# A gMLP beginning in tiles of 256 tokens, with separate buffers for the first four value blocks

### Which function is being tuned?

```python
def rmsnorm(x, g):
    xf = x.astype(jnp.float32)
    y = xf * lax.rsqrt(jnp.mean(xf * xf, axis=-1, keepdims=True) + EPS)
    return (y * g.astype(jnp.float32)).astype(x.dtype)

def gmlp_mixer(h, w_in, v_norm_g, w_s, b_s, w_out):
    z = jax.nn.gelu(h @ w_in)
    u, v = jnp.split(z, 2, axis=-1)
    v = rmsnorm(v, v_norm_g)
    pos_chunk = jnp.arange(128) // 64
    w = jnp.where((pos_chunk[:, None] >= pos_chunk[None, :])[None], w_s, 0)
    v = v.reshape(B, S // 128, 128, 8, 128)
    s = jnp.einsum('gij,bnjgc->bnigc', w, v) + b_s.T[None, None, :, :, None]
    return (u * s.reshape(B, S, 1024)) @ w_out

h = h + gmlp_mixer(rmsnorm(h, a_norm_g[0]), ...)
```

### What was edited?

U of tile 0 is made alone, slice by slice of the weights (`pe_U_first`), into a buffer `u0` of its own; U of tile 1 is an ordinary `pe_U`. The gelus of value blocks 0 to 3 and their norms write four buffers each (`v4`, `vn4`). The begin lists of all engines now hold tile 1 too: U of tile 2 stands before S 0 and before S 1, T 2 before the spatial transposes. A one-column Square (which brings the table load with it) is placed at the start of ScalarE's list, the first input load goes ahead of the gain's, and the powers of the input norms follow all issues of the value weights. The tile loops of all five engines start at 2 (one is shown).

```diff
@@ -171,6 +171,9 @@
         self.prod = [c.at(198656 + 2048 * a, [8, 128], BF16) for a in range(2)]
         self.xo = c.at(202752, [1024], BF16)
         self.bs128 = c.at(204800, [8, 128], BF16)
+        self.vn4 = [c.at(16384 + 2048 * a, [1024], BF16) for a in range(4)]
+        self.v4 = [c.at(24576 + 4096 * a, [1024], F32) for a in range(4)]
+        self.u0 = c.at(40960, [8, 256], F32)
         self.wsf = c.at(49152, [8, 128], F32)
         self.wsb = c.at(53248, [8, 128], BF16)
         self.identf = c.at(55296, [128], F32)
@@ -211,21 +212,41 @@
         self.s_res = c.sem("a_res")
         self.s_xo = c.sem("a_xo")
 
+    def v_at(self, n):
+        return self.v4[n] if n < 4 else self.v_sb
+
+    def vn_at(self, n):
+        return self.vn4[n] if n < 4 else self.vn[n % 2]
+
+    def u_at(self, i):
+        return self.u0 if i == 0 else self.u_sb[:, i % 2, :, :]
+
 
 
     def pe_begin(self, e):
 
+
         self.pe_T(e, 0)
+        self.pe_U_first(e)
         self.pe_T(e, 1)
-        self.core.turns += 2
-        self.pe_U_wide(e)
+        self.pe_U(e, 1, 0)
+        self.pe_U(e, 1, 1)
         self.pe_V_wide(e)
+        self.pe_T(e, 2)
         self.pe_wsT(e)
+        self.pe_U(e, 2, 0)
         self.pe_S(e, 0)
+        self.pe_U(e, 2, 1)
         self.pe_S(e, 1)
         self.pe_O(e, 0)
-        self.pe_T(e, 2)
+        self.pe_S(e, 2)
         self.pe_O(e, 1)
+        self.pe_S(e, 3)
+        self.pe_V(e, 4)
+        self.pe_O(e, 2)
+        self.pe_V(e, 5)
+        self.pe_T(e, 3)
+        self.pe_O(e, 3)
 
     def pe_tile(self, e, i):
         self.pe_U(e, i + 1, 0)
@@ -248,28 +269,26 @@
             e.wait_ge(self.s_xn, n + 1)
             self.core.pe_transposes(e, self.xn[n % 2], b + s).then_inc(self.s_T, 1)
 
-    def pe_U_wide(self, e):
-        c = self.core
-        for f in range(4):
-            c.pe_take_unit(e, ("aUw", f), ("uw", self.s_uw), 2 * f + 2)
-        e.wait_ge(self.s_hnT, 4)
+    def pe_U_first(self, e):
+        c = self.core
+        b = [c.pe_take_unit(e, ("aU0", q), ("u", self.s_u), q + 1) for q in range(4)]
+        e.wait_ge(self.s_hnT, 2)
         for k in range(8):
-            e.wait_ge(self.core.s_win[k], 16)
+            e.wait_ge(c.s_win[k], 16)
             for f in range(8):
-                ins = e.matmul(c.bank(f), lhsT=self.Wu[:, k, f * 128:(f + 1) * 128],
-                               rhs=self.hnT[:, k, :, :].rearrange("p a b -> p (a b)"), start=(k == 0), stop=(k == 7))
-                if k == 7:
-                    ins.then_inc(self.s_Uw, 1)
+                ins = e.matmul(c.bank(b[f // 2] + f % 2, 256), lhsT=self.Wu[:, k, f * 128:(f + 1) * 128],
+                               rhs=self.hnT[:, k, 0, :], start=(k == 0), stop=(k == 7))
+                if k == 7 and f % 2:
+                    ins.then_inc(self.s_U, 1)
 
     def pe_V_wide(self, e):
         c = self.core
-        for n in range(4):
-            c.pe_take_unit(e, ("aV", n), ("v", self.s_v), n + 1)
+        b = [c.pe_take_unit(e, ("aV", n), ("v", self.s_v), n + 1) for n in range(4)]
         for k in range(8):
             e.wait_ge(self.s_wv[k], 16)
             for n in range(4):
                 for half in range(2):
-                    ins = e.matmul(c.bank(2 * n + half), lhsT=self.hnT[:, k, n // 2, (n % 2) * 128:(n % 2) * 128 + 128],
+                    ins = e.matmul(c.bank(b[n] + half), lhsT=self.hnT[:, k, n // 2, (n % 2) * 128:(n % 2) * 128 + 128],
                                    rhs=self.Wv[:, k, half * 512:(half + 1) * 512], start=(k == 0), stop=(k == 7))
                 if k == 7:
                     ins.then_inc(self.s_V, 1)
@@ -285,7 +304,7 @@
 
     def pe_U(self, e, i, part):
         c = self.core
-        b = c.pe_take_unit(e, ("aU", i, part), ("u", self.s_u), 2 * (i - 2) + part + 1)
+        b = c.pe_take_unit(e, ("aU", i, part), ("u", self.s_u), 2 * i + part + 3)
         e.wait_ge(self.s_hnT, 2 * i + 2)
         for q in range(4):
             f = 4 * part + q
@@ -312,7 +331,7 @@
             e.wait_ge(self.s_wsT, 3)
             e.wait_ge(self.s_bs, 6)
         e.wait_ge(self.s_vn, n + 1)
-        vn = self.vn[n % 2]
+        vn = self.vn_at(n)
         for g in range(8):
             out = c.ps[:, b * 512 + g * 128: b * 512 + (g + 1) * 128]
             e.matmul(out, lhsT=vn[:, g * 128:(g + 1) * 128], rhs=self.wsT[:, g, :], start=True, stop=False)
@@ -334,23 +353,34 @@
 
 
     def act_begin(self, e):
+        e.wait_ge(self.core.const_sem, 2)
+        e.activation(out=self.norm.st[:, 3, 3:4], in_=self.identf[:, 0:1], func=AF.Square)
         for n in range(4):
             self.act_sq_in(e, n)
-        for f in range(8):
-            e.wait_ge(self.s_Uw, f + 1)
-            e.activation(out=self.u_sb[:, :, f, :], in_=self.core.bank(f).rearrange("p (a b) -> p a b", a=2, b=256),
-                         func=AF.Gelu_apprx_tanh).then_inc(self.s_uw, 1)
+        self.act_gelu_u_first(e)
+        self.act_gelu_u(e, 1, 0)
+        self.act_gelu_u(e, 1, 1)
+        self.act_sq_in(e, 4)
+        self.act_sq_in(e, 5)
         self.act_gelu_v(e, 0)
+        self.act_gelu_v(e, 1)
+        self.act_gelu_v(e, 2)
         self.act_sq_v(e, 0)
-        self.act_gelu_v(e, 1)
+        self.act_gelu_v(e, 3)
         self.act_sq_v(e, 1)
-        self.act_gelu_v(e, 2)
+        self.act_gelu_u(e, 2, 0)
         self.act_sq_v(e, 2)
-        self.act_sq_in(e, 4)
-        self.act_gelu_v(e, 3)
         self.act_sq_v(e, 3)
-        self.act_sq_in(e, 5)
+        self.act_gelu_u(e, 2, 1)
         self.act_sq_out(e, 0)
+        self.act_sq_out(e, 1)
+        self.act_gelu_v(e, 4)
+        self.act_sq_v(e, 4)
+        self.act_sq_in(e, 6)
+        self.act_sq_in(e, 7)
+        self.act_sq_out(e, 2)
+        self.act_gelu_v(e, 5)
+        self.act_sq_v(e, 5)
 
     def act_tile(self, e, i):
         self.act_sq_out(e, 2 * i - 1)
@@ -372,26 +402,34 @@
             e.wait_ge(self.s_T, n - 1)
         self.norm.act_square(e, n, self.hin[n % 6], self.xn[n % 2])
 
+    def act_gelu_u_first(self, e):
+        for q in range(4):
+            b = self.core.place[("aU0", q)]
+            e.wait_ge(self.s_U, q + 1)
+            e.activation(out=self.u0[:, 2 * q:2 * q + 2, :], in_=self.core.ps[:, b * 512:(b + 2) * 512].rearrange(
+                "p (a b) -> p a b", a=2, b=512)[:, :, 0:256], func=AF.Gelu_apprx_tanh).then_inc(self.s_u, 1)
+
     def act_gelu_u(self, e, i, part):
         b = self.core.place[("aU", i, part)]
-        e.wait_ge(self.s_U, 2 * (i - 2) + part + 1)
-        e.wait_ge(self.s_prod, 2 * i - 2)
-        e.activation(out=self.u_sb[:, i % 2, 4 * part:4 * part + 4, :].rearrange("p a b -> p (a b)"),
+        e.wait_ge(self.s_U, 2 * i + part + 3)
+        if i >= 3:
+            e.wait_ge(self.s_prod, 2 * i - 2)
+        e.activation(out=self.u_at(i)[:, 4 * part:4 * part + 4, :].rearrange("p a b -> p (a b)"),
                      in_=self.core.ps[:, b * 512: b * 512 + 1024], func=AF.Gelu_apprx_tanh).then_inc(self.s_u, 1)
 
     def act_gelu_v(self, e, n):
         b = self.core.place[("aV", n)]
         e.wait_ge(self.s_V, n + 1)
-        if n >= 1:
+        if n >= 5:
             e.wait_ge(self.s_vn, n)
-        e.activation(out=self.v_sb, in_=self.core.ps[:, b * 512: b * 512 + 1024],
+        e.activation(out=self.v_at(n), in_=self.core.ps[:, b * 512: b * 512 + 1024],
                      func=AF.Gelu_apprx_tanh).then_inc(self.s_v, 1)
 
     def act_sq_v(self, e, n):
         e.wait_ge(self.s_v, n + 1)
-        if n >= 2:
+        if n >= 6:
             e.wait_ge(self.s_S, n - 1)
-        self.vnorm.act_square(e, n, self.v_sb, self.vn[n % 2])
+        self.vnorm.act_square(e, n, self.v_at(n), self.vn_at(n))
 
     def act_sq_out(self, e, n):
         e.wait_ge(self.s_res, n + 1)
@@ -409,28 +447,40 @@
         self.dve_xn(e, 0)
         self.dve_xn(e, 1)
         self.dve_hnT(e, 0)
+        self.dve_hnT(e, 1)
         self.dve_xn(e, 2)
-        self.dve_hnT(e, 1)
         self.dve_xn(e, 3)
         self.dve_hnT(e, 2)
         self.dve_hnT(e, 3)
         self.dve_spatial(e)
+        self.dve_xn(e, 4)
+        self.dve_xn(e, 5)
         e.wait_ge(self.s_gv, 16)
-        self.dve_vn(e, 0)
-        self.dve_vn(e, 1)
-        self.dve_wsT(e)
-        self.dve_prod(e, 0)
-        self.dve_xn(e, 4)
-        self.dve_prod(e, 1)
-        self.dve_vn(e, 2)
-        self.dve_res(e, 0)
-        self.dve_xn(e, 5)
         self.dve_hnT(e, 4)
         self.dve_hnT(e, 5)
-        e.wait_ge(c.s_cw, 64)
+        self.dve_vn(e, 0)
+        self.dve_wsT(e)
+        self.dve_vn(e, 1)
+        self.dve_vn(e, 2)
+        self.dve_prod(e, 0)
+        self.dve_vn(e, 3)
+        self.dve_prod(e, 1)
+        self.dve_res(e, 0)
+        self.dve_prod(e, 2)
+        e.wait_ge(self.core.s_cw, 64)
         self.dve_xo(e, 0)
-        self.dve_vn(e, 3)
         self.dve_res(e, 1)
+        self.dve_prod(e, 3)
+        self.dve_xo(e, 1)
+        self.dve_vn(e, 4)
+        self.dve_xn(e, 6)
+        self.dve_res(e, 2)
```

(47 more changed lines are left out.)

### What did one profiled run look like?

How to read it: one execution, slowest core, us unless ns; L and a number is a source line. 1 busy time by engine, 2 the same in 40 slices (tenths; PEclk the granted TensorE clock), 3 DMA queues, 4 the chain that set the end, 5 groups by cost and what they waited for, 6 DMA issues and landing times.

```text
span 3045.1 us, 51197 instructions; the slowest of 8 cores (3015.5 to 3045.1 us)
## 1 busy us (share of the span) xinstructions
PE 2869.3 (94%) x17864; PEld 1481.9 (49%) x17864; DVE 1944.2 (64%) x3041; ACT 1355.0 (44%) x2440; POOL 710.3 (23%) x899
## 2 busy tenths in 40 slices
PE   5999997988999999999999999989999999999998
PEld 2566653433344444343666666654444444444443
DVE  2555556576695686866455555557596695685875
ACT  2344445233353453434366646665353353453442
POOL 2222234132232332322000000003232232322322
PEclk9999999999999999999999999999999999999999
DMA  8455599596344343043544444444402012012011
GB/s 155 118 133 132 133 156 128 120 112 135 90 77 113 78 92 106 1 166 118 112 112 112 112 112 112 112 153 164 147 8 70 22 49 70 15 56 70 1 56 42
DMA packets 286641, 294.49 MB, mean 97 GB/s; under 512 B 174898, under 2 KB 221234, under 8 KB 284084
## 3 DMA queue, kind: packets, MB, share of 16 engines
q1 hardware_dynamic: 225156, 224.63, 27.3%
q0 software_dynamic: 61232, 66.59, 14.3%
HBM read 197.85 MB, written 126.35 MB: 106 GB/s over the span
## 4 chain that ended last, share of the span: by engine, by line
PE 66%; DVE 16%; issue 10%; DMA 4%; ACT 2%; POOL 1%; SPq 1%; DVEq 0%; ACTq 0%; POOLq 0%
PE ps L716 20%; PE ps L699 15%; DVE big L792 8%; DVE big L798 6%; PE ps L1047 4%; PE ps L1007 4%; PE ps L1022 4%; PE ps L1034 4%; PE ps L330 4%; PE ps L293 3%; PE ps L304 3%; PE ps L1093 2%; PE ps L1070 2%; DVE big L795 1%; DMA big<-f_w_down 1%
## 5 line engine op out<-in xcount | busy, mean ns | idle before, releaser
L699 PE MATMUL ps<-big 128*128 128x512 bf16 x5632 | 1235.0, 380 | 23.1 <-DVE big L798 8.1
L699 PEld LDWEIGHTS ps<-big 128*128 128x128 bf16 x5632 | 547.4, 98 | 706.0 <-issue 61.9
L716 PE MATMUL ps<-big 128*128 128x512 bf16 x2816 | 636.6, 390 | 80.7 <-DVE big L798 36.3
L841 POOL TENSOR_TENSOR big<-big 128x512 bf16<-128x512 f32 x352 | 448.6, 1274 | 827.3 <-ACT big L749 818.8
L795 DVE SCALAR_TENSOR_TENSOR big<-ps,big 128x510 f32<-128x510 f32 x704 | 526.8, 748 | 75.1 <-DVE big L792 2.3
L742 ACT ACTIVATE big<-ps,big 128x512 f32<-128x512 f32 x704 | 529.0, 775 | 42.4 <-PE ps L699 42.1
L792 DVE SCALAR_TENSOR_TENSOR big<-ps,big 128x511 f32<-128x511 f32 x704 | 521.7, 741 | 18.2 <-ACT big L742 11.1
L716 PEld LDWEIGHTS ps<-big 128*128 128x128 bf16 x2816 | 280.7, 100 | 436.1 <-issue 121.9
L132 ACT ACTIVATE big<-big 128x1024 bf16<-128x1024 f32 x192 | 202.6, 1055 | 587.3 <-DVE big L806 269.3
L749 ACT ACTIVATE big<-big 128x512 f32<-128x512 f32 x352 | 221.6, 630 | 468.7 <-DVE big L798 431.2
L140 POOL TENSOR_SCALAR big<-big 128x1 f32<-128x1 f32 x192 | 62.8, 327 | 1470.5 <-ACT big L132 1468.3
(11 more groups left out here) (89 smaller groups left out, 1964.1 us busy)
## 6 DMA issues: line engine op xcount, KB each, us to landing
hmid<-big SPq DMA_DIRECT2D x96, 512.0 KB, 2.7
big<-hmid SPq DMA_DIRECT2D x64, 512.0 KB, 4.1
big<-hin SPq DMA_DIRECT2D x32, 512.0 KB, 5.5
xf<-big SPq DMA_DIRECT2D x64, 256.0 KB, 2.4
big<-hmid SPq DMA_DIRECT2D x16, 1024.0 KB, 6.2
hout<-big SPq DMA_DIRECT2D x32, 512.0 KB, 2.6
big<-f_w_in POOLq DMA_DIRECT2D x22, 512.0 KB, 8.8
win<-f_w_in POOLq DMA_DIRECT2D x22, 512.0 KB, 5.8
```

What stands on the lines that cost most here:

```text
L699: ins = e.matmul(c.bank(b + half), lhsT=W[:, k, c0:c0 + 128], rhs=self.hnT[t % 2][:, k, :], start=(k == 0), stop=(k == 7))
L716: ins = e.matmul(c.bank(u + half), lhsT=self.gated[:, k, b * 128:(b + 1) * 128], rhs=self.Wd[:, k, half * 512:(half + 1) * 512], start=(k ...
L841: e.tensor_tensor(out=self.gated[:, j, :], in0=self.accG[n % 3], in1=self.accU[n % 3], op=ALU.mult).then_inc(self.s_prod, 1)
```

### How fast was the old version?

| what | value |
|---|---|
| time, median of 3 runs | 3048.71 us (3043.64 to 3486.08) |
| time of the profiled execution | 3046.73 us |
| its span, slowest core (core 5) | 3045.1 us |
| spans of the 8 cores | 3015.5 to 3045.1 us |
| granted TensorE clock, mean of a core | 0.974 to 0.978 |
| busy: PE, DVE, ACT, POOL | 94%, 64%, 44%, 23% |

### What was expected?

Transfers, then a serial chain, bind the beginning. Tile 2 starts near 60 + 34 + 3 = 97 us instead of 118.65, 21 us earlier; 3048.7 - 21 = 3028 us, range 3018 to 3040.

### Faster or slower?

Change in run time: -0.42%.

Over 20 runs of each, the changed kernel takes 3031.89 us (median) and the kernel before 3046.54 us. The ratio is 0.9958 with a 95% interval of 0.9944 to 0.9971, so about 13 us are gained, 9 to 17 by the interval. Ratios here leave out executions in which a die's clock fell for long, and where a profiled execution was such a one, its numbers are those of the four cores of the other die. The profiled execution of the changed kernel has spans of 2999.7 to 3026.2 us (core 3 the slowest), against 3015.5 to 3045.1 us.

The account below looks back on a forecast made before the run.

Parts of the forecast that it names:

- What bounds the beginning: Up to about 58 us: weight transfers bind, then a serial value-block chain; little moves earlier, value product ends at 60 us.
- The work due before tile 2: TensorE between value product and tile 2: the same products remain due, 23.61 plus 9.7 us, with spatial transposes some 34 us.
- The allowance of 3 us: Before tile 2: first block's gelu, square, power and product, plus block 6 or 7's load delaying tile 3's transposes one or two us.
- The filler: TensorE before the first spatial product: U of tile 2 fills the wait; no separate size given.
- That all of it reaches the end: From tile 2 on: TensorE is full and nothing is given back, so the whole 21 us reach the end, 3028 us.
- The feared way to be slower: Thin U of tile 0 leaves TensorE at half clock through U of tile 1 and value product: some 25 us more, 3053 us.

### Why was the prediction right in kind and too large in size?

**The main cause.** Most of the gain comes from the buffers for the first four value blocks, with the lists that use them. The measure is the stretch between the end of the value product and the start of tile 2, mean of the eight cores: 57.3 us before, 40.4 us with the whole change. With one buffer, the gelu of a block waited until the norm's product of the block before had read it: the gelus began at 58.76, 63.57, 68.36 and 79.00 us on the slowest core. The last was so late for two more reasons: the square of block 2, which shares a buffer for normed values with block 0, waited 2.5 us for S of block 0, and its norm's product, ready to run at 74.2 us, stood behind the norm of input block 4 and the product u * s of block 1 in VectorE's list until 77.63 us:

```profile
76.50 1.22 DVE L497 TENSOR_TENSOR big<-ps,big 128x1024 bf16<-128x1024 f32 x1
77.63 1.27 DVE L148 SCALAR_TENSOR_TENSOR big<-big 128x1024 bf16<-128x1024 f32 x1
```

A gelu that waits keeps its PSUM unit (two banks), and so it held up work on TensorE that does not need its value: O of block 0 stood 6.9 us for the gelu of block 3 before the change, and with one gelu buffer put back into the changed kernel the spatial transposes stood 3.9 us and U of tile 2 4.2 us. That one step back, with only the order of ScalarE's gelus and squares adapted to it, made the stretch 48.8 us (four cores), 8.4 us longer. The other way round, four buffers for the gelus and four for the normed values put into the kernel before, with the lists reordered to use them, shortened it from 57.3 to 43.5 us. Part of these 13.8 us can be the order of VectorE's list alone: it moved the last step of the spatial weights ahead of the norm of block 1, and before the change the first S had waited 9.3 us for that step. So the gelu buffers are shown to be worth 8.4 us of the 16.9; how the rest is shared between the buffers for the normed values, VectorE's list and the early transposes of tile 2 is open. In time the kernel with the four buffers took 0.9947 [0.9929, 0.9964] of the time before, the whole change 0.9958 [0.9944, 0.9971], the changed kernel with one gelu buffer 0.9986 [0.9958, 1.0015]. The Trainium skill says in "Perfetto Trace Analysis", section "Optimization Strategy", that consistent bubbles, the same gap repeated on the engine that should be full, can mean too little SBUF or PSUM for the next tile. TensorE's waits before the change were not one repeated gap (9.3, 6.9 and 2.6 us), but the cause was of that kind, and the two were tied together: the SBUF buffer was short, and the wait showed as a PSUM unit that did not come free.

**What bounds the beginning** (transfers up to 58 us, then a serial chain): right, but for the chain the forecast named neither the PSUM unit that a waiting gelu keeps nor the place of the spatial weights' last step in VectorE's list. The last weight slice still set the end of the value product, 60.2 us on average against 60.6 before, as forecast at 60. Making U of the first tile alone contributed nothing visible: with U of tiles 0 and 1 made together again the stretch was 40.0 us and the value product ended at 58.4 us.

**The work due before tile 2** (34 us of products): consistent with the runs. With own buffers for input blocks 6 and 7 the stretch on one core was 37.6 us, of which 1.7, 1.1 and 0.6 us were waits that the trace names. That leaves 34.2 us.

**The allowance of 3 us for what is left of the chain and for the load of block 6 or 7**: this is the step that failed, in size. The stretch was 40.4 us, 6.4 us over the 34 us of products, so the term was 3.4 us too small. The load of block 7 was named, but as one or two us. On the slowest core TensorE stood 3.5 us at its transposes, because the load goes into the buffer of block 1 and waits for that block's norm and for its store, which took 5.95 us; the O behind it then took 4.35 us instead of 3.45. Giving blocks 6 and 7 buffers of their own took 2.6 us off the stretch. What was left on one core of that kernel is 1.1 us for the spatial weights' last step, 0.6 us for a transpose's copy, and 1.7 us of block 7's wait, whose norm stands behind a residual in VectorE's list.

**The filler** (U of tile 2 fills the wait for the first spatial product): right, but small. With both parts of U put back behind O of block 1 the stretch grew by 3.2 us only, to 43.6 us: on one core TensorE idled 5.3 us before the first S but waited 1.7 us at block 7, instead of 3.5 us on the slowest core of the changed kernel.

**That all of it reaches the end** (21 us, 3028 us): tile 2 started 17.3 us earlier and the last O of the mixer 16.9 us, so the full tiles in between gave nothing back, as forecast. The time fell by 14.7 us between the medians, 9 to 17 us by the interval. Cores that leave the mixer early do wait longer for the down weights of the first FFN: in the changed kernel the two earliest, at 425 and 426 us, waited 14.8 and 12.4 us, two later ones, at 431 and 437 us, not at all. But the mean wait over the cores is 5.0 us before and 7.2 changed, 5.1 us with U of tiles 0 and 1 together, 5.5 with own input buffers, 3.7 with the four buffers on the kernel before, and 5.7 with the late U, which leaves the mixer later than the changed kernel. So a loss there as a rule is not shown. The predicted 3028 us is only 4 us below the measured 3031.9 us, and part of that is luck: the forecast gain was 6 us too large, but it was taken off 3048.7 us, the median of three runs, which is 2.2 us above the 3046.5 us of twenty.

**The feared way to be slower** (half clock through U of tile 1 and the value product) did not come. The clock did fall in the thin U of tile 0 on some cores: on the slowest core of the changed kernel the granted clock was 0.50 from 30 to 35 us, where 8 matmuls took 1.86 us instead of 1.03. But it came back: there 40 of the value matmuls ran in 8.79 us, 0.22 us each, and the granted clock was 1.00 from 40 to 80 us. The price put on this, 25 us, does not follow from its terms: half clock through U of tile 1 (2 x 3.49 us) and the value product of four blocks (4 x 3.45 us) would add 20.8 us by this estimate.

### What carries over to other kernels?

When an engine waits for a unit of PSUM, look one step further: what does the instruction that should empty it wait for? Here separate buffers behind the gelus were worth 8.4 us of the stretch when they alone were taken away, and U of tile 2 as a filler 3.2 us. Look also at what stands ahead of a small step in an engine's list: before the change the last step of the spatial weights, at which the first S waited, stood behind a norm that it does not need. After a stage is packed tighter, count again every buffer that is reused in it with a store and a load between: the turnaround that was hidden in a loose stage (here load of block 7 behind store of block 1) becomes the next wait.

### What did the runs show of the hardware?

TensorE's clock fell with idling and came back with work. Two matmuls of S in the kernel before, after 9.3 us of idling, in the chain of waits (start us, us):

```profile
70.96 0.11 PE ps L318
71.06 0.11 PE ps L319
```

and in the changed kernel:

```profile
69.71 0.06 PE ps L337
69.77 0.06 PE ps L338
```

A 128-column matmul started every 0.11 us at the lower level (1.2 GHz, granted 0.50 from 70 to 73 us) and every 0.06 us at full clock (2.4 GHz, granted 1.00 from 60 to 80 us). The Trainium skill, "TensorE: Matmul & The Clock Gate", Part 1, section "Wait — 56ns, not 53.3ns?", has 106.7 and 55.6 ns for these two; the traces agree. So the idle time cost twice, and filling it gave back the wait and the clock: the first O took 6.19 us before (granted 0.53 from 80 to 86 us) and 3.47 us after.

The end of the value product spread much more over the cores once the weight slices were issued without the norms' powers between them: from 54.9 to 64.0 us in the changed kernel, against 59.0 to 62.7 us before, with 60.2 and 60.6 us as means. The five experiments with that order of issue spread over 53.1 to 64.1 us, the one with the order before over 58.7 to 61.1 us. The slowest core sets the time, so an earlier mean there may be worth less than it seems. That the order of issue is the cause was not tried by itself.
